# Re-placed TensorE waits and the tree multiplies of the gated linear attention, in a three-layer transformer kernel

## The diff under test

It keeps what is computed. The parts are:

- Even layer: three of the memory's feature transpositions go ahead of the small product, with another order of banks.
- Fox attention: ScalarE does one small exponential before the loop, the eight bfloat16 products of `keep_clock` are issued to bank 5 after the scores of step 1, and the retention statistics are taken every third step in place of every fourth.
- Odd layer: VectorE writes the first half of the odd keys only and ScalarE copies the second; three tasks of the compressed branch get later places; `keep_clock` after the scores of step 1.
- Second block: the turn of the index weights and the index scores get later places, and the wait for all 24 relus moves into the tree's first product. The squares on ScalarE move.
- Tree: VectorE multiplies both halves of every level and GpSimd none. The last mixing, `mixed(NL + 1)`, moves from after the key copies to before the last level's masked copy, with two of the last four top-k rounds.

```diff
...
 FEATURE_BANKS = (6, 4, 5, 7)
+MEM_BANKS = (6, 5, 7, 4)
 FEATURE_ORDER = {"even_y": (0, 1, 4, 5, 6, 7, 2, 3), "sec_y": (0, 1, 2, 3, 6, 7, 4, 5)}
...
-    return FEATURE_ORDER.get(use, range(NK))[at], FEATURE_BANKS[at % 4]
+    banks = MEM_BANKS if use == "mem" else FEATURE_BANKS
+    return FEATURE_ORDER.get(use, range(NK))[at], banks[at % 4]
...
 W_HGO = 1
-KEYS_ASIDE = (0, 1, 2, 3, 5, 6)
...
             load(G_M[:, :, :], c["tree_masks"], "sec_tables")
-
-            def tree_keys(l):
-
-                def low_half(ap):
-
-                    return ap.rearrange("p h (n s) -> p (h n) s", s=2 * HALVES[l])[:, :, 0:HALVES[l]]
-
-                pool.wait_ge(sem("hg_exp"), l + 1)
-                low = low_half(G_E[:, l % 2])
-                nc.gpsimd.tensor_tensor(low, low, low_half(G_F[:, 4:8, :]), ALU.mult).then_inc(sem("hg_keys"), 1)
-
-            def beside_split(name, r, *levels):
-
-                for l in levels:
-                    tree_keys(l)
-                split(CH[name] + R + r // R * R, 1, range(r % R, r % R + 1))
-
-            beside_split("sa_n", 4)
-            beside_split("sa_n", 5, 0)
-            beside_split("sa_n", 6, 1)
-            beside_split("sa_n", 7)
-            beside_split("hg_n", 0, 2)
-            beside_split("hg_n", 1, 3)
+            split(CH["sa_n"] + 2 * R, 1)
+            split(CH["hg_n"] + R, 1, range(2))
             pool.wait_ge(sem("mean_sa"), 1)
             power(RS[:, 0:56], SS[:, 0:56]).then_inc(sem("rstd_sa"), 1)
-            beside_split("hg_n", 2)
-            beside_split("hg_n", 3)
-            beside_split("hg_n", 4, 5)
-            beside_split("hg_n", 5)
-            beside_split("hg_n", 6, 6)
-            beside_split("hg_n", 7)
+            split(CH["hg_n"] + R, 1, range(2, R))
+            split(CH["hg_n"] + 2 * R, 1)
             pool.wait_ge(sem("mean_hgo"), 1)
...
+            nc.scalar.activation(SUM[:, 0:1], HALF[:, 0:1], ACT.Exp)
             for p in range(4):
...
                     fox_high(2 + p)
-                if t == 3 and p < NT:
-                    act.wait_ge(sem("gn_centered"), p + 1)
-                    nc.scalar.activation(E_UT[:, 8 + p, :], H[:, p, 512:D], ACT.Square).then_inc(
+                if s % 3 == 2 and s < 3 * NT:
+                    t = s // 3
+                    act.wait_ge(sem("gn_centered"), t + 1)
+                    nc.scalar.activation(E_UT[:, 8 + t, :], H[:, t, 512:D], ACT.Square).then_inc(
                         sem("gn_squared"), 1)
...
             cmp_high(0)
+            for j in range(4):
+                act.wait_ge(bank_free, 4 + OUT["odd_kv"] + 4 + j + 1)
+                nc.scalar.activation(O_K[rows_of(1), j // 2, 2 * (j % 2):2 * (j % 2) + 2, :],
+                                     O_K[rows_of(0), j // 2, 2 * (j % 2):2 * (j % 2) + 2, :], ACT.Copy)
             split(CH["odd_qa"], 1)
...
-                if n == 1:
+                if n == 0:
                     cmp_hidden(1)
...
                     nc.scalar.activation(G_F[:, 0:4, :], G_F[:, 0:4, :], ACT.Silu).then_inc(sem("hg_qk"), 1)
+                if n == 6:
+                    sa_squares(1)
                 if n >= 4 and n < 7:
...
                     nc.scalar.drain()
-                if n in (5, 7):
-                    sa_squares((n - 5) // 2)
+                if n == 5:
+                    sa_squares(0)
...
                     dve.wait_ge(sem("ret_taken"), 4)
-                t = s // 4
+                t = s // 3
                 stat = SS[:, 8 * t:8 * t + 8]
-                if t < NT and s % 4 == 0:
+                if t < NT and s % 3 == 0:
                     v.tensor_reduce(stat, H[:, t, 512:D].rearrange("p (h d) -> p h d", d=HD), AX.X, ALU.add)
...
                     v.tensor_scalar(stat, stat, 1.0 / HD, None, ALU.mult).then_inc(sem("gn_mean"), 1)
-                t = s // 4 - 1
+                t = s // 3 - 1
                 stat = SS[:, 8 * t:8 * t + 8]
-                if t >= 0 and s % 4 == 0:
+                if 0 <= t < NT and s % 3 == 0:
                     dve.wait_ge(sem("gn_squared"), t + 1)
...
                 for gg in range(2):
-                    for half in range(2):
-                        last = v.tensor_tensor(O_K[rows_of(half), j // 2, 2 * (j % 2) + gg, :],
-                                               PS[rows_of(gg), j, :], RB["odd"][rows_of(gg), :], ALU.mult)
+                    last = v.tensor_tensor(O_K[rows_of(0), j // 2, 2 * (j % 2) + gg, :],
+                                           PS[rows_of(gg), j, :], RB["odd"][rows_of(gg), :], ALU.mult)
                 last.then_inc(bank_free, 1)
...
                 lo, up = halves(G_E[:, l % 2], s)
-                one = v.tensor_tensor(up, up, halves(G_F[:, 0:4, :], s)[1], ALU.mult)
-                if l not in KEYS_ASIDE:
-                    one = v.tensor_tensor(lo, lo, halves(G_F[:, 4:8, :], s)[0], ALU.mult)
-                one.then_inc(sem("hg_mixed"), 1)
+                v.tensor_tensor(up, up, halves(G_F[:, 0:4, :], s)[1], ALU.mult)
+                v.tensor_tensor(lo, lo, halves(G_F[:, 4:8, :], s)[0], ALU.mult).then_inc(sem("hg_mixed"), 1)
...
                 mixed(l + 1)
+                if l == NL - 1:
+                    top_rounds(2, range(12, 14))
+                    mixed(NL + 1)
                 products(l)
...
                     sem("hg_kt"), 1)
-            mixed(NL + 1)
             dve.wait_ge(sem("hg_lasts"), 1)
...
                     hg_take()
-                if 2 <= u < 6:
-                    top_rounds(2, range(10 + u, 11 + u))
+                if 2 <= u < 4:
+                    top_rounds(2, range(12 + u, 13 + u))
                 if u == 6:
...
             project("even_qk", False, "even", 1)
+            pe.wait_ge(sem("mem_loaded"), 16)
+            features("mem", range(3))
             small(0, "even")
-            pe.wait_ge(sem("mem_loaded"), 16)
             pe.wait_ge(sem("forget_taken"), 1)
-            features("mem")
+            features("mem", range(3, NK))
             project("even_v", True, "even")
...
                     ret_back(3)
+                if s == 1:
+                    keep_clock(5, 1)
                 if 2 <= s < FOX_UNITS + 2:
...
-                if (r, at) == (0, 1):
+                if (r, at) == (0, 2):
                     cmp_turn_hidden(1)
...
                     cmp_scores(1)
-                if (r, at) == (3, 2):
+                if (r, at) == (3, 3):
                     cmp_values(0)
...
                     pair_scores(s, [part[:, 2 + q, :] for part in O_S], [part[:, b, :] for part in O_S])
+                if u == 1:
+                    keep_clock(5, 1)
                 if u == 2:
...
             small(2, "sec")
-            pe.wait_ge(sem("index_w_rows"), 1)
-            for t in range(NT):
-                last = nc.tensor.transpose(PS[:, 5, 8 * t:8 * t + 8], IWR[:, P * t:P * t + P], ID[0:8, 0:8])
-            last.then_inc(sem("index_w_turned"), 1)
-            pe.wait_ge(sem("index_k"), 1)
-            pe.wait_ge(sem("index_w_taken"), 1)
+
+            def index_turn():
+
+                pe.wait_ge(sem("index_w_rows"), 1)
+                for t in range(NT):
+                    last = nc.tensor.transpose(PS[:, 5, 8 * t:8 * t + 8], IWR[:, P * t:P * t + P], ID[0:8, 0:8])
+                last.then_inc(sem("index_w_turned"), 1)
...
+            def beside_index(c, at):
+
+                if c == 0 and at == 1:
+                    index_turn()
+                if c == 0 and at == 2:
+                    pe.wait_ge(sem("index_k"), 1)
+                    pe.wait_ge(sem("index_w_taken"), 1)
+                if at == 2:
+                    index_scores(c)
+
             for i in range(2):
                 block_products(CH["hg_f"] + R * i, OUT["hg_f"] + 4 * i, False, "sec",
-                               between=lambda r, at, i=i: at == 0 and index_scores(R * i + r))
-            pe.wait_ge(sem("index_relu"), 24)
+                               between=lambda r, at, i=i: beside_index(R * i + r, at))
             NL = len(HALVES)
...
                     pe.wait_ge(sem("hg_mixed"), l + 1)
-                    if l in KEYS_ASIDE:
-                        pe.wait_ge(sem("hg_keys"), KEYS_ASIDE.index(l) + 1)
                 else:
                     pe.wait_ge(sem("hg_qk"), 1)
+                    pe.wait_ge(sem("index_relu"), 24)
                 for h in range(4):
...
```

## The computation

```python
def retention_norm(o):                      # end of retention, even layer
    mu = jnp.mean(o, axis=-1, keepdims=True)
    var = jnp.mean(jnp.square(o - mu), axis=-1, keepdims=True)
    return (o - mu) * lax.rsqrt(var + GN_EPS)

def compress_blocks(a, idx, pe, w1, w2):    # odd layer, keys and values
    ...
    return jax.nn.silu(ab @ w1) @ w2

def hgrn2_mix(q, f_logit, i, g, lb, out_gain):   # second block
    ...
    def step(S, inp):
        qc, kc, vc, gc = inp
        b = jnp.cumsum(gc, axis=2)
        o_inter = jnp.einsum('bhck,bhkv->bhcv', qc * jnp.exp(b), S)
        diff = b[:, :, :, None, :] - b[:, :, None, :, :]
        decay = jnp.exp(jnp.where(causal[:, :, None], diff, -jnp.inf))
        A = jnp.einsum('bhtk,bhtsk,bhsk->bhts', qc, decay, kc)
        o = o_inter + jnp.einsum('bhts,bhsv->bhtv', A, vc)
        ...
        return S, o

def dsa_mix(q, k, v, iq, ik, iw, q_gain, k_gain):   # second block
    ...
        s = jnp.einsum('bqhd,bsd->bqhs', iqb.astype(f32), ik32)
        score = jnp.einsum('bqh,bqhs->bqs', iwb, jax.nn.relu(s))
        score = jnp.where(visible[None], score, -jnp.inf)
        _, idx = lax.top_k(score, topk)
        ...
```

## Where the time went without the edit

| what | value |
|---|---|
| median of 3 runs | 1441.36 us (1439.41 to 1446.12) |
| profiled execution, time / span | 1442.76 / 1440.7 us |
| TensorE matmul busy | 1397.8 us, 97% of the span |
| VectorE / ScalarE / GpSimd busy | 599.6 / 613.2 / 643.7 us (42 / 43 / 45%) |
| granted TensorE clock, mean | 0.992 |
| wait before `cmp_second` (L1995) and `cmp_turn_hidden` (L1986), for ScalarE | 1.6 and 0.8 us |
| wait before `cmp_values` (L2032), for VectorE | 0.9 us |
| wait before a transposition in `features` (L1732), for GpSimd's `h_tokens` | 1.3 us |
| waits before the index scores (L2116) and `index_w_rows` turn (L2104), for VectorE | 1.3 and 0.8 us |

### Profiler output for the unedited kernel

How to read it: one execution, slowest core, us unless ns; L and a number is a source line. 1 busy time by engine, 2 the same in 40 slices (tenths; PEclk the granted TensorE clock), 3 DMA queues, 4 the chain that set the end, 5 groups by cost and what they waited for, 6 DMA issues and landing times.

```text
span 1440.7 us, 19561 instructions
## 1 busy us (share of the span) xinstructions
PE 1397.8 (97%) x7241; PEld 1084.1 (75%) x7241; DVE 599.6 (42%) x1125; ACT 613.2 (43%) x1160; POOL 643.7 (45%) x350
## 2 busy tenths in 40 slices
PE   8999998999999999999999998989999999999999
PEld 6777883678778786666886687875788888888887
DVE  2114104722542255777243789978323232332000
ACT  5222233734123337887253566446344343443110
POOL 2953543664346523333344755730243444444431
PEclk9999999999999999999999999999999999999999
DMA  7643522023234410112224232111123323323230
GB/s 214 120 102 91 129 88 68 2 67 88 73 117 132 117 59 16 31 32 82 74 59 148 74 96 59 59 59 59 45 82 94 102 88 96 93 87 102 88 117 30
DMA packets 79453, 120.23 MB, mean 83 GB/s; under 512 B 8480, under 2 KB 43472, under 8 KB 78992
## 3 DMA queue, kind: packets, MB, share of 16 engines
q1 hardware_dynamic: 77152, 114.21, 27.5%
q0 software_dynamic: 2208, 4.98, 1.3%
q10 hardware_dynamic: 16, 0.00, 0.0%
HBM read 114.95 MB, written 4.19 MB: 83 GB/s over the span
## 4 chain that ended last, share of the span: by engine, by line
PE 78%; issue 7%; DVE 4%; POOL 4%; ACT 3%; DVEq 2%; DMA 1%; POOLq 0%; ACTq 0%; SPq 0%
PE psum L1760 20%; PE psum L1762 20%; PE psum L1761 20%; POOL weight_low L509 4%; PE psum L1772 3%; PE psum L1809 3%; PE psum L1792 3%; PE psum L1732 1%; PE psum L2142 1%; PE psum L2116 1%; DVEq L1476 1%; PE psum L1927 1%; PE psum L1917 1%; ACT pair_probs L826 1%; PE psum L2032 1%
## 5 line engine op out<-in xcount | busy, mean ns | idle before, releaser
L509 POOL TENSOR_TENSOR weight_low<-weight_raw,weight_high 128x1024 fp32r<-128x1024 f32 x187 | 457.2, 2449 | 571.5 <-ACT weight_high L755 294.2
L1760 PE MATMUL psum<-act_ring,weight_high 128*128 128x512 f32 x704 | 282.4, 401 | 3.3 <-issue 2.4
L1762 PE MATMUL psum<-act_ring,weight_low 128*128 128x512 f32 x704 | 278.1, 395 | 0.0
L1761 PE MATMUL psum<-act_ring,weight_high 128*128 128x512 f32 x704 | 277.3, 394 | 0.0
L755 ACT ACTIVATE weight_high<-weight_raw 128x1024 fp32r<-128x1024 f32 x104 | 109.6, 1060 | 346.3 <-PE psum L1762 339.5
L1760 PE MATMUL psum<-weight_high,act_ring 128*128 128x512 f32 x480 | 194.6, 405 | 6.0 <-DVE odd_k L1354 2.3
L1762 PE MATMUL psum<-weight_high,act_ring 128*128 128x512 f32 x480 | 190.9, 398 | 0.0
L1761 PE MATMUL psum<-weight_low,act_ring 128*128 128x512 f32 x480 | 190.7, 397 | 0.0
L1760 PEld LDWEIGHTS psum<-act_ring,weight_high 128*128 128x128 f32 x704 | 132.4, 188 | 39.1 <-issue 7.6
L1762 PEld LDWEIGHTS psum<-act_ring,weight_low 128*128 128x128 f32 x704 | 132.5, 188 | 33.8
L1761 PEld LDWEIGHTS psum<-act_ring,weight_high 128*128 128x128 f32 x704 | 132.5, 188 | 30.8
(11 more groups left out here) (363 smaller groups left out, 2119.6 us busy)
## 6 DMA issues: line engine op xcount, KB each, us to landing
weight_raw<-in_w_ffn_in SPq DMA_DIRECT2D x88, 256.0 KB
weight_raw<-in_even_w_in SPq DMA_DIRECT2D x32, 512.0 KB
weight_raw<-in_w_in SPq DMA_DIRECT2D x24, 512.0 KB
weight_raw<-in_w_ffn_out SPq DMA_DIRECT2D x22, 512.0 KB
weight_raw<-in_odd_w_in SPq DMA_DIRECT2D x20, 512.0 KB
weight_raw<-in_even_w_out SPq DMA_DIRECT2D x8, 512.0 KB
weight_raw<-in_odd_w_in SPq DMA_DIRECT2D x16, 256.0 KB
weight_raw<-in_odd_w_out SPq DMA_DIRECT2D x8, 512.0 KB
```

The costliest lines, as they stand in the source:

```text
L509: nc.gpsimd.tensor_tensor(WL[:, r], RAW[:, r], WH[:, r].bitcast(f32), ALU.subtract).then_inc(split_ready, 1)
L1760: mm(bank, hi_l, hi_r, start=start, stop=False, skip_group_check=True)
L1761: mm(bank, hi_l, lo_r, start=False, stop=False, skip_group_check=True)
L1762: return mm(bank, lo_l, hi_r, start=False, stop=stop, skip_group_check=True)
```

## On the chip

New time over old: 0.9875, so faster.

The changed kernel takes 1426.16 us (median of 4 runs, 1424.40 to 1426.68). The kernel before took 1443.74 us in the 4 runs that stand beside it (1439.41 to 1448.93). The ratio is 0.9875 with a 95% interval of 0.9837 to 0.9912. In a later comparison, of 5 runs with 11 runs of the kernel before, it took 1424.51 us against 1439.72 us, ratio 0.9893 (0.9874 to 0.9913). So it is faster by 1.1% in one comparison and 1.25% in the other, by 15 to 18 us. The profiled span went from 1440.7 to 1424.4 us, 16.3 us less.

A forecast was written before the change was run, and what follows sets the result against it. TensorE was taken to bound the kernel, busy for 97% of the span. Waits won (8 to 11 us) plus clock (3 to 4 us with fox), less VectorE's perhaps 0 to 3 us, gave about 12 us, hence 1430 us, range 1420 to 1438 us.

The forecast's parts named there:

- TensorE bounds the kernel: Whole kernel: TensorE is busy for 97% of the span, so only short waits and half-clock products can be won.
- 17 us of waits on the list: TensorE's waits: pair_probs 4.5, odd_k 2.3, hg_state 1.9, late bank 1.8, compressed branch 3.3, h_tokens 1.3, index 2.1 us.
- half to two thirds: Share of the 17 us of TensorE waits counted as won, 8 to 11 us.
- The state's wait: TensorE's wait for hg_state, listed at 1.9 us; the last mixing was to leave the path to it.
- a wait of 1.8 us from the list: TensorE's wait for a bank that ScalarE takes late, 1.8 us.
- The clock gives 3 to 4 us with fox: Attentions: eight products in the idle time should hold TensorE's clock, winning 3 to 4 us with fox.
- The odd attention's share: Odd attention's start: some 6 us of work at clock 0.50 take double the time, about 3 us lost.
- The 1 us that the prediction hoped for inside the tree: At 890 us TensorE's clock is 0.81, costing about 1 us.
- Fox's waits: Listed TensorE waits: pair_probs at the start of the attentions, 4.5 us in all, and h_tokens, 1.3 us.
- A task in another place can wait there again: Reason to count only half to two thirds of 17 us: a task in a later place can wait again.
- VectorE pays 0 to 3 us for six more multiplies: Tree: multiplies alone take 1.2 us, side by side with GpSimd's a median of 2.6 us; cost perhaps 0 to 3 us.
- The way to the slower side: Tree: VectorE falls behind by 16 us, TensorE waits each level, clock drops: 1449 us; slower by over 0.5% 0.06.

The follow-up runs named there:

- four small parts undone: Changed kernel without the early exponential, index turn and scores at earlier places, relu wait ahead of the tree, squares on earlier ScalarE turns: 1429.14 us, ratio 0.9926.

## Looking back

### Why the prediction was right, and where its sizes were off

The main cause of the measured gain is idle time of TensorE that ended in three places off the tree. Most came from the odd layer, where ScalarE took over half of the writing of the odd keys and three tasks of the compressed branch moved to later places: its stretch went from 252.7 to 245.3 us, TensorE's idle time in it from 6.7 to 0.8 us. With this part alone undone the stretch took 252.5 us and the kernel 1431.95 us, 0.48% under the kernel before, where the full change is 1.1 to 1.25% under it. Next came the last mixing, which left the path between the key copies and the state: with it alone put back the stretch behind the tree took 31.3 us in place of 27.0 us and the kernel 1431.5 us. The index gave 2.0 us, 1.9 of which went again when its tasks were put back, and the clock that was held in the odd attention 1.5 to 2.2 us. The keys' multiplies, six of which went from GpSimd to VectorE, gave nothing that a run shows.

- *TensorE bounds the kernel, and only short waits and products at half clock can be won: right.* Its busy share went from 97 to 98%, and 7.4 + 2.0 + 4.4 us of the 16.3 us by which the span shrank came from the three stretches with waits (the odd layer, the index, the stretch behind the tree).
- *Of 17 us of waits on the list, half to two thirds are won, 8 to 11 us: the mechanism was right and the size too low.* The three stretches gave 13.8 us, less 1.2 us that the tree grew. One fraction was used for all waits. In the odd layer the list had 5.6 us, and 7.4 us came: TensorE's idle time fell by 5.9 us and its busy time by 1.5 us, from 246.0 to 244.5 us, for nearly the same products. Part of that may be overlap: in an unbroken run a product of 0.39 us starts 0.24 us behind the last one, and each of the five waits on the list broke such a run. No trace splits the 1.5 us up. The state's wait was listed at 1.9 us, and its stretch gave 4.4 us, since a mixing of about 3 us left the path and two top-k rounds left the memory attention's steps. Inside the tree the fraction was nought: a wait of 1.8 us from the list and one of 2.2 us went, and a single one of 7.7 us took their place. It comes with the keys on VectorE: eight traces with them there have it, three with them on GpSimd don't. With the squares of the top-k attention's heads back at their later turn on ScalarE (and three more parts outside the tree undone) the tree took 105.0 us, not more than the changed kernel's 105.8 us.
- *The clock gives 3 to 4 us with fox, the even layer's attention: too high.* Eight bfloat16 products fill the first long wait of each attention. The odd attention's share, priced at 3 us, came out at 1.5 to 2.2 us: without them the clock falls to 0.50 in the odd attention, and its stretch takes 223.7 us in place of 221.5 us. In fox it stays at 1.00 without them: 45.4 us without and 46.1 us or more with them. The 1 us that the prediction hoped for inside the tree was not won: the clock rose there, but fell to 0.50 behind the wait of 7.7 us.
- *Fox's waits.* Before, a table load of 1.28 us stood right ahead of ScalarE's first exponential there, and the first wait was 2.2 us; a small exponential ahead of the loop moved the load to where ScalarE was idle, and without the eight products the first wait is then 0.8 us. Fox took 47.8 us before and 46.2 us after. But the kernel before with the keys moved alone has the same fox and took 46.0 us in it: in four microseconds behind the same wait of 2.2 us the granted clock was 0.50 in the one trace and 1.00 in the other. So no gain is shown. The Trainium skill, page "ScalarE: Activation LUTs", section "What ACT_TABLE_LOAD costs", has the load as an instruction of the engine; the trace has it as one, with its 1.28 us.
- *A task in another place can wait there again: right, in fox too.* The change takes the retention statistics every third step in place of every fourth. ScalarE's square for them now comes ahead of its input:

```profile
267.25 0.63 ACT L929 ACTIVATE even_qk<-h_tokens 128x512 f32<-128x512 f32 x1 [3.29 <-POOL h_tokens L609]
267.78 0.47 ACT L792 ACTIVATE even_v<-psum 128x384 f32<-128x384 f32 x1
268.40 0.41 PE L1775 MATMUL psum<-identity,pair_probs 128*128 128x128 f32 x2 [2.24 <-ACT even_v L792]
```

ScalarE stands for 3.29 us for GpSimd, the copy behind the square is late, and TensorE waits for it for 2.2 us. All nine traces with the new step of the statistics have this wait, the two with the old one don't. In two of the nine the clock fell to 0.50 behind it, and just these two took 47.6 us for fox, where the changed kernel took 46.1 to 46.2 us. The wait of 1.3 us for GpSimd at fox's end is gone, with one of 0.7 us in its place. No run tests the statistics' step alone.

- *VectorE pays 0 to 3 us for six more multiplies, since each takes 1.2 us undisturbed: right in its price.* Their median fell from 2.6 to 1.2 us, and the tree went from 104.8 to 106.0 us; in other traces with its keys on VectorE it took 104.8 to 105.8 us. With the keys back on GpSimd the kernel took 1424.40 us against 1424.51 us in five rounds. On the kernel before, the move alone took 1442.93 us against 1440.09 us, a small loss that its trace doesn't place.
- *The way to the slower side, 16 us by disturbed multiplies of 2.6 us each: did not come.* It did come that VectorE falls behind and TensorE drops its clock, once: a wait of 7.7 us with VectorE busy for all of it, and a clock of 0.50 behind it. The tree was hardly longer for it. The chain that ended last had lain on TensorE for 43 us of the tree and now lies on VectorE for 76 us, so TensorE had room to wait; that the wait is free for this reason is read from the chain and was not tested by itself.
- *1430 us, a gain of 12 us:* measured 1426.16 us, a gain of 17.6 us by the medians and 16.3 us by the spans. The waits were put too low and the clock too high, and it is in part luck that the two errors offset each other. Of the 16.3 us, fox's 1.6 us rest on a fall of the clock in the one trace of the kernel before and are not shown to be the change's.

### What to carry to other kernels

Cut two traces at the same instructions and compare the lengths of the stretches. The list of waits alone understates a stretch that TensorE bounds (5.6 us listed, 7.4 us won) and overstates one that another engine paces (the tree: 4.0 us listed, none won).

Where a trace speaks of a few microseconds and the times overlap, profile the same program a second time before believing it: here 4.2 us of a tree's length went away.

A filler that holds the clock is to be tried place by place: in one attention it gave 2.2 us, in the other, where the clock stayed up without it, it gave nothing.

A task that is moved earlier on an in-order engine holds up all that stands behind it there. A square moved ahead of its input kept ScalarE waiting for 3.3 us and, through the copy behind it, TensorE for 2.2 us.

### What the runs showed of the hardware

The same program doesn't take the same time in each execution where VectorE and GpSimd read SBUF side by side. With the keys on GpSimd the tree took 101.8 us once and 106.4 us once, and five rounds spread over 1422.62 to 1429.18 us. With them on VectorE, beside GpSimd's splits of the weights, the changed tree took 104.8 to 106.0 us in five traces, and five rounds spread over 1423.79 to 1425.16 us; but a variant with them there, four small parts undone, spread over 1426.42 to 1433.06 us. From the odd layer on, the stretches off the tree that an edit left alone kept their length within 0.2 us from trace to trace where the clock stayed at 1.00. That the shared port is the reason for the tree's spread is argued, not shown.

The clock doesn't fall at each wait of the same length. In the kernel before, fox's first long wait of 2.2 us was followed by four microseconds at 0.50; in the kernel with the keys moved alone, the same wait in the same code was followed by 1.00, and fox took 46.0 us in place of 47.8 us. In fox's new wait of 2.2 us, seven traces kept 1.00 and two fell to 0.50. It went the other way at the index: after the same waits of 0.8 and 1.3 us the clock stayed at 1.00 in the kernel before, and in the kernel with the keys moved alone the window's mean was 0.98 and it took 88.3 us in place of 86.8 us.
